# Unchecked page numbers, one run of compression products, and values between the transposes of a prompt attention

**Profiler page.** One profiled execution on the slowest core, in us unless ns is written; L12 is line 12 of the kernel. 1 busy time (PEld: TensorE's weight loads), 2 busy tenths in 40 slices (PEclk: granted clock), 3 DMA queues, 4 the chain that ended last, 5 costly groups with the idle time before them and its releaser, 6 DMA issues. The chain is left out here.

```text
span 3043.1 us, 67474 instructions
## 1 busy us (share of the span) xinstructions
PE 2627.5 (86%) x24822; PEld 1722.3 (57%) x24822; DVE 1188.7 (39%) x3103; ACT 828.3 (27%) x1926; POOL 124.1 (4%) x217
## 2 busy tenths in 40 slices
PE   6999888899995559799998799978888887888878
PEld 4556455566664444345546688856666665555534
DVE  2121345545544932101100000036666665666633
ACT  1111344433332210001100000025556554444400
POOL 0000000011110100000000000000000001222100
PEclk9999899999998679899998899999999998989989
DMA  4000200177775141331106477630000003777732
GB/s 177 23 15 13 68 1 1 33 219 223 223 216 97 21 149 56 118 144 49 39 27 179 146 226 224 198 131 2 2 2 2 2 2 113 220 213 225 237 112 75
DMA packets 313027, 321.33 MB, mean 106 GB/s; under 512 B 72587, under 2 KB 289979, under 8 KB 312380
## 3 DMA queue, kind: packets, MB, share of 16 engines
q1 hardware_dynamic: 226268, 233.55, 24.9%
q10 hardware_dynamic: 86432, 83.47, 9.1%
HBM read 289.86 MB, written 30.27 MB: 105 GB/s over the span
## 5 line engine op out<-in xcount | busy, mean ns | idle before, releaser
L2203 PE MATMUL bank<-cm_room 64*64 64x114 f32 (+1 forms) x4608 | 296.9, 441 | 5.9 <-DMA cm_room<-cache_nsa_kv 5.7
L2203 PEld LDWEIGHTS bank<-cm_room 64*64 64x64 f32 x4608 | 253.0, 163 | 46.8 <-DMA cm_room<-cache_nsa_kv 6.8
L2023 PE MATMUL bank<-cm_room 128*128 128x512 f32 (+3 forms) x576 | 225.0, 551 | 0.0
L2507 PE MATMUL bank<-ident,np_p 128*128 128x128 f32 x1056 | 160.7, 282 | 41.0 <-ACT np_pT L2597 21.5
L2589 ACT ACTIVATE np_p<-np_p,np_nmax 128x640 f32<-128x640 f32 (+7 forms) x256 | 184.6, 726 | 8.1 <-DVE np_nmax L2644 8.1
L314 PE MATMUL bank<-ev_hT,ev_w 128*128 128x384 f32 (+1 forms) x576 | 177.9, 469 | 6.1 <-ACT zaT L257 6.1
L2498 PE MATMUL bank<-kk,np_q 64*128 64x320 f32 (+5 forms) x832 | 151.6, 474 | 31.9 <-DVE np_nmax L2644 24.8
L2023 PEld LDWEIGHTS bank<-cm_room 128*128 128x128 f32 (+1 forms) x576 | 103.9, 182 | 117.3 <-issue 106.4
L2522 PEld LDWEIGHTS bank<-kv,np_pT 128*64 128x64 f32 x4224 | 133.4, 138 | 53.2 <-issue 49.1
L954 PE MATMUL bank<-ident,ms_pg 128*128 128x128 f32 x1024 | 133.4, 283 | 31.5 <-DMA ms_pg<-cache_mla 23.4
L2597 ACT ACTIVATE np_pT<-bank 128x512 f32<-128x512 f32 (+1 forms) x208 | 109.2, 531 | 175.8 <-PE bank L2507 175.5
(11 more groups left out here) (519 smaller groups left out, 3844.9 us busy)
## 6 DMA issues: line engine op xcount, KB each, us to landing
ms_pg<-cache_mla SPq DMA_DIRECT2D x388, 144.0 KB, 2.7
ns_pg<-cache_nsa_kv SPq DMA_DIRECT2D x320, 128.0 KB, 2.8
cm_room<-cache_nsa_kv ACTq DMA_DIRECT2D x262, 128.0 KB, 4.0
cm_room<-cache_nsa_kv SPq DMA_DIRECT2D x250, 128.0 KB, 4.1
ns_pg<-cache_nsa_kv ACTq DMA_DIRECT2D x192, 128.0 KB, 3.3
ms_pg<-cache_mla ACTq DMA_DIRECT2D x124, 144.0 KB, 3.5
ev_w<-w_in_even SPq DMA_DIRECT2D x8, 768.0 KB, 11.2
cm_room<-w_in_odd SPq DMA_DIRECT2D x24, 256.0 KB, 6.7
```

The source lines that it names most:

```text
L2023: t = nc.tensor.matmul(bank[:n, f, 0:hi - lo], hT[:, i // 3 % 2, k, at:at + n], wt[:, k, lo:hi], start=k == 0, stop=k == KD - 1)
L2203: t = nc.tensor.matmul(out(blk)[kind * HD:(kind + 1) * HD], phi[blk * BLK:(blk + 1) * BLK, kind, x, :], rows(kind, blk, x), start=x == 0, ...
L2507: t = nc.tensor.transpose(bank[:, f, (m - lo) * P:(m - lo + 1) * P], p[:, u % NB, hd, b * P:(b + 1) * P], c["ident"][:])
```

**Timings so far.**

| what | value |
|---|---|
| time, median of 3 runs | 3043.06 us (3036.63 to 3044.13) |
| time of the profiled execution | 3044.95 us, span 3043.1 us |
| busy TensorE / weight loads / VectorE / ScalarE | 2627.5 / 1722.3 / 1188.7 / 828.3 us |
| TensorE's products of compression (L2203, pages) | 296.9 us, 4608 records of 441 ns |
| transposes of prompt attention (L2507) | 160.7 us, idle before them 41.0 us |
| values of prompt attention (L2522) | 151.0 us, no idle time before them |
| scores of prompt attention (L2498) | 151.6 us, idle before them 31.9 us |

**Computes.**

```python
# layer one, sample: all past latent rows of the 64 pages of each sample
mla_past = cache_mla[li, page_table].reshape(db, PAST_LEN, MLA_KV_LORA + MLA_ROPE)

# layer two: keys and values of blocks of 64 rows are compressed to one row each
def nsa_compress(k, pe, phi1, phi2):
    kb = k[:, :nc * NSA_BLOCK].reshape(B, nc, NSA_BLOCK, G, d) + pe[None, None, :, None, :]
    kb = kb.transpose(0, 1, 3, 2, 4).reshape(B, nc, G, NSA_BLOCK * d)
    return jax.nn.silu(kb @ phi1) @ phi2

# the three branches, joined by gates
o = gate[:, :, 0] * o_cmp + gate[:, :, 1] * o_sel + gate[:, :, 2] * o_win
```

**Patch.** Page numbers are clamped once by VectorE, and all five places that load them leave out the runtime check. In compression the positions become page 0 of unit 0 and the prompt's eight tiles pages 1 to 8 (VectorE copies them there); one run of products covers them, a unit is 58 pages, and the two small products of the own rows come behind unit 1. In prompt attention the loop of TensorE goes: two chunks of transposes of unit u, one chunk of values of unit u-1, the scores, and then transposes and values by turns. The programs of ScalarE and VectorE there stay as they were.

```diff
@@ load_constants
+        @block.vector
+        def _(dve):
+            dve.wait_ge(s_load, 48)
+            nc.vector.tensor_scalar(c["pages"][:], c["pages"][:], 0.0, float(POOL - 1), ALU.max, ALU.min)
@@ every load of page numbers
-            _, pages = nc.values_load_multi_w_load_instructions(..., min_val=0, max_val=POOL - 1)
+            _, pages = nc.values_load_multi_w_load_instructions(..., min_val=0, max_val=POOL - 1, skip_runtime_bounds_check_because=CLAMPED)
@@ odd_projection
-                phi_pages(nc, act, mybir.EngineType.Activation, a, c, early, 0, 0, soon)
+                phi_pages(nc, act, mybir.EngineType.Activation, a, c, early, 0, PRE, PRE + soon)
@@
-CU = 57
-CP = DB * NPAGE
+PRE = 1 + NTILE
+CU = 58
+CP = PRE + DB * NPAGE
@@ phi_load
-    eng.dma_start(early["pe"][:, half, :], a[("nsa_pe_k", "nsa_pe_v")[half]][0]).then_inc(early["s_w"], 16)
+    for kind, pe in enumerate(("nsa_pe_k", "nsa_pe_v")):
+        for gg in range(NG):
+            eng.dma_start(pg[rows, 0, 0, (NG * kind + gg) * HD:(NG * kind + gg + 1) * HD], a[pe][0]).then_inc(early["s_w"], 16)
@@ compress, scalar
-                act.wait_ge(S["bias"], 1)
-                nc.scalar.activation(bias[:], bank[:, 4, 0:1], ACT.Copy).then_inc(S["biasd"], 1)
-
-                act.wait_ge(S["accp"], 1)
+                act.wait_ge(S["acc"], 1)
+                nc.scalar.activation(bias[:], bank[:, 0, 0:1], ACT.Copy).then_inc(S["biasd"], 1)
                 act.wait_ge(S["biasd"], 1)
-                nc.scalar.activation(hidp[:], bank[:, 0:2, 0:NC], ACT.Silu, bias=bias[:]).then_inc(S["hidp"], 1)
+                act.wait_ge(S["own"], 1)
+                nc.scalar.activation(hidp[:], bank[:, 0:2, 2:2 + NC], ACT.Silu, bias=bias[:]).then_inc(S["hidp"], 1)
@@ compress, tensor
-                pe.wait_ge(s_w, 16 * 8)
-                for x in range(HD):
-                    for kind in range(2):
-                        t = nc.tensor.matmul(bank[kind * HD:(kind + 1) * HD, 4, 0:1], phi[:BLK, kind, x, :], pe_sb[:, kind, x:x + 1], start=x == 0, stop=x == HD - 1)
-                t.then_inc(S["bias"], 1)
...
-                hidden(lambda blk: bank[:, blk, 0:NC].rearrange("p (i g) -> p i g", g=NG), own_rows).then_inc(S["accp"], 1)
-                pe.wait_ge(S["hidp"], 1)
...
+                pe.wait_ge(s_w, 16 * 14)
+                pe.wait_ge(S["own"], 1)
...
+                    if n == 1:
+                        own_products()
@@ compress, vector
+                nc.vector.tensor_copy(pg[:, 0, 1:PRE, :], kv[:, :, 0:2 * KVW]).then_inc(S["own"], 1)
@@ nsa_prompt, tensor
                 for u in range(n):
-                    for ci in range(len(chunks(u))):
+                    turns, values = len(chunks(u)), len(chunks(u - 1)) if u >= 1 else 0
+                    for ci in range(min(2, turns)):
                         turn(u, ci)
-                    for v in issued[u]:
-                        scores(v)
-                    if u >= 1:
-                        for ci in range(len(chunks(u - 1))):
+                    for ci in range(max(turns - 2, values, 1)):
+                        if ci < values:
                             weighted(u - 1, ci)
+                        if ci == 0:
+                            for v in issued[u]:
+                                scores(v)
+                        if ci + 2 < turns:
+                            turn(u, ci + 2)
```

More of the change, by code:

```diff
@@ L29 @@
 POOL = (DB * NPAGE * 5 + 3) // 4
+CLAMPED = "load_constants clamps every page number to the pool on the chip"
 EPS = 1e-6
@@ L556, in _ @@
                 for first, at in ((0, 0), (4, 4), (8, 8), (3 * NPAGE // 4, 12)):
-                    _, pages = nc.values_load_multi_w_load_instructions(c["pages"][0:1, first:first + 4], engines=[mybir.EngineType.SP], min_val=0, max_val=POOL - 1)
+                    _, pages = nc.values_load_multi_w_load_instructions(c["pages"][0:1, first:first + 4], engines=[mybir.EngineType.SP], min_val=0, max_val=POOL - 1, skip_runtime_bounds_check_because=CLAMPED)
                     for j, page in enumerate(pages, at):
@@ L896, in numbers @@
         def numbers(kind, first, count):
-            _, pages = nc.values_load_multi_w_load_instructions(c["pages"][0:1, first:first + count], engines=[kind], min_val=0, max_val=POOL - 1)
+            _, pages = nc.values_load_multi_w_load_instructions(c["pages"][0:1, first:first + count], engines=[kind], min_val=0, max_val=POOL - 1, skip_runtime_bounds_check_because=CLAMPED)
             return pages
@@ L1870, in odd_projection @@
         soon = 20
-        assert at >= PHI_EL + soon * 2 * KVW
+        assert at >= PHI_EL + (PRE + soon) * 2 * KVW
         wq = place(KD * NW).rearrange("p (k n) -> p k n", k=KD)
@@ L1878, in odd_projection @@
         qsc = place(KD)
-        early["soon"], early["mid"] = soon, (soon + CU + 1) // 2
-        tk = sb("op_tk", [NS, 6 * KVW])
+        early["soon"], early["mid"] = PRE + soon, (PRE + soon + CU + 1) // 2
+        tk = place(6 * KVW)[:NS]
         s_x = [cleared(nc, ctx, f"op_s_x{k}") for k in range(NX)]
@@ L2142, in phi_load @@
 def phi_load(eng, a, early, half):
-    phi = phi_room(early)[0]
+    phi, pg = phi_room(early)
     rows = slice(half * BLK, (half + 1) * BLK)
@@ L2155, in phi_pages @@
         last = min(first + 16, hi)
-        _, pages = nc.values_load_multi_w_load_instructions(c["pages"][0:1, n * CU + first:n * CU + last], engines=[kind], min_val=0, max_val=POOL - 1)
+        _, pages = nc.values_load_multi_w_load_instructions(c["pages"][0:1, n * CU + first - PRE:n * CU + last - PRE], engines=[kind], min_val=0, max_val=POOL - 1, skip_runtime_bounds_check_because=CLAMPED)
         for j, page in enumerate(pages, first):
@@ L2173, in compress @@
         phi, pg = phi_room(early)
-        phi2, pe_sb, s_w, s_page = (early[k] for k in ("phi2", "pe", "s_w", "s_page"))
+        phi2, s_w, s_page = (early[k] for k in ("phi2", "s_w", "s_page"))
         bias = sb("cm_bias", [P, 1])
-        hid = sb("cm_hid", [P, 2, 2, 2 * NPAGE])
-        hidp = sb("cm_hidp", [P, 2, NC])
-        names = ["bias", "acc", "hid", "out", "ev", "dv", "accp", "biasd", "hidp", "outp", "evp"]
+        hid = kv[:, 0:2, 0:2 * KVW].rearrange("p b (h n) -> p b h n", h=2)
+        hidp = kv[:, 2, 0:2 * NC].rearrange("p (h n) -> p h n", h=2)
+        names = ["own", "acc", "hid", "out", "ev", "dv", "biasd", "hidp", "outp", "evp"]
         S = {n: cleared(nc, ctx, "cm_s_" + n) for n in names}
         SP, AC = mybir.EngineType.SP, mybir.EngineType.Activation
+        fetched = [size - (PRE if n == 0 else 0) for n, size in enumerate(sizes)]
         segments = []
         for n, size in enumerate(sizes):
-            at = n * CU
+            at = max(n * CU, PRE)
             while at < n * CU + size:
-                b = at // NPAGE
-                to = min((b + 1) * NPAGE, n * CU + size)
-                segments.append((n, b, at - n * CU, at - b * NPAGE, to - at))
+                b = (at - PRE) // NPAGE
+                to = min(PRE + (b + 1) * NPAGE, n * CU + size)
+                segments.append((n, b, at - n * CU, at - PRE - b * NPAGE, to - at))
                 at = to
@@ L2234, in _, with own_products @@
             def _(pe):
-                pe.wait_ge(s_w, 16 * 8)
-                for x in range(HD):
-                    for kind in range(2):
-                        t = nc.tensor.matmul(bank[kind * HD:(kind + 1) * HD, 4, 0:1], phi[:BLK, kind, x, :], pe_sb[:, kind, x:x + 1], start=x == 0, stop=x == HD - 1)
-                t.then_inc(S["bias"], 1)
-                def own_rows(kind, blk, x):
-                    return kv[blk * BLK:(blk + 1) * BLK, :, kind * KVW:(kind + 1) * KVW].rearrange("p i (g x) -> p i g x", g=NG)[:, :, :, x]
-                hidden(lambda blk: bank[:, blk, 0:NC].rearrange("p (i g) -> p i g", g=NG), own_rows).then_inc(S["accp"], 1)
-                pe.wait_ge(S["hidp"], 1)
[L2247 to L2250, removed]
+                pe.wait_ge(s_w, 16 * 14)
+                pe.wait_ge(S["own"], 1)
+                def own_products():
+                    pe.wait_ge(S["hidp"], 1)
+                    nc.tensor.matmul(bank[:HD, 5, 0:2 * NC], phi2[:HD], hidp[:HD].rearrange("p h n -> p (h n)"), start=True, stop=True)
+                    for gg in range(NG):
+                        t = nc.tensor.matmul(bank[:2 * NTILE, 6, gg * HD:(gg + 1) * HD], hidp[HD:].rearrange("p h (i g) -> p g (h i)", g=NG)[:, gg, :], phi2[HD:], start=True, stop=True)
+                    t.then_inc(S["outp"], 1)
                 def products(b):
@@ L2270, in _ @@
                 for n, size in enumerate(sizes):
-                    pe.wait_ge(s_page[n % 2], 16 * sum(sizes[n % 2:n + 1:2]))
+                    pe.wait_ge(s_page[n % 2], 16 * sum(fetched[n % 2:n + 1:2]))
                     if n >= 2:
@@ L2278, in _ @@
                     hidden(lambda blk: bank[:, 2 * (n % 2) + blk, 0:2 * size].rearrange("p (j g) -> p j g", g=NG), rows).then_inc(S["acc"], 1)
```

(5 more changed lines are left out.)

**Estimate beforehand.** Three changed stages, each bound by TensorE and what feeds it: 3043 - 31 (page reading) - 22 (compression) + 40 (prompt attention) = 3030 us; predicted 3028 us, from 2990 to 3060.

**After the run.** Change in run time: -3.2%.

The kernel takes 2943.16 us in the median (2938.78 to 2946.82), against 3040.28 us before in the same series: a ratio of 0.968, with a 95% interval from 0.966 to 0.970. The change saves 97 us, three per cent; the forecast was 3028 us, 15 us less than before. The profiled executions have spans of 3043.1 and 2940.4 us, and the stages of the two traces differ as follows. A stage is taken from the first start to the last start of the groups that it begins and ends with; by this measure the MLA sample stage before ends at 952.6 us, and not at 930.

A forecast was written before the change was run, and what follows sets the result against it.

The forecast's parts named there:

- The step that failed: Page reading, both sample stages: about 0.17 us less per page, recovering 18 and 13 us of TensorE's idle time, 31 together.
- Compression: Start of compression: first unit near 1670 instead of 1697.09, 27 us earlier; nine more columns cost 5 us; net 22 us.
- the step that was blamed: Prompt attention: values and scores before the third chunk delay exponentials, 1.3 us in each of 64 long units; net 40 lost.
- The way to slower: Prompt attention: late exponentials cost all 83 us, short units give nothing back, making 3073 us; slower overall had chance 0.22.
- the short units: Prompt attention: each short unit was to gain 0.6 us, set against about 1.3 us lost in each long one.

**Why the prediction was wrong.**

The main cause of the measured outcome is that the check of the page numbers at run time is gone. With the numbers unchecked and nothing else changed, the kernel took 2932.7 us against 3046.2 before: 113 us less, more than the whole change saves (97 us).

The step that failed. The forecast took the 23.4 and 21.5 us for which TensorE idled on pages, and put the gain at 18 and 13, "31 together". It measured 39 and 55, some 95 us. The mechanism, a queue that spends less on each page, was right in kind; the term was mis-sized by a factor of three, because it was bounded by the idle time that the profile puts down to DMA, and the slow readers cost more than that. In these two stages it also put the clock and ScalarE's program at nothing. Three things were in the trace before and were not used:

- SyncE's queue waited 3.6 us in the MLA sample stage and not at all at the pages of sample attention. Such a program can set the pace, and then a stage shrinks by what the program sheds, up to the next limit: 372 checks of 0.165 us are 61 us, and 320 are 53. The MLA sample stage gave 39 and then stood at TensorE (315.1 of 317 us busy, SyncE now waiting 53.0 us); sample attention gave 55, all of it and 2 more.
- With the gaps the granted clock was lower, 0.97 and 0.90 of 2.4 GHz in the two stages (a mean over the levels of 1.2 and 2.4 GHz); after the change it was 0.99 in both, and with one queue's checks put back 0.92 to 0.97. TensorE's idle time fell by 26 and 30 us, and its busy time by 13 and 26 for the same instructions. The Trainium skill, on its page "TensorE: Matmul & The Clock Gate", Part 1, says that the clock follows how busy the array has been lately; by that rule gaps cost twice, and the traces agree with those 39 us of busy time.
- ScalarE's program carries checks as well. With SyncE's checks alone put back, the MLA sample stage took 348.5 us and sample attention 327.8; with ScalarE's alone, 356.7 and 296.5 (317 and 272 without, 356 and 328 with both). So SyncE's pace alone does not explain it: in the MLA stage each queue by itself brings nearly all of the old time back, and with ScalarE's checks alone SyncE itself waited 82.1 us there. ScalarE checked sixteen numbers in a row once for each sample, and was late with pages and evictions; with nearly as many checks four at a time the stage fell from 356.7 to 328 us. Why 11 us remain over 317 was not tried.

The Trainium skill, in "DMA: Bandwidth & Descriptors", section "Issuing engines are not separate DMA queues", says that spreading DMAs over engines saves only the sequencer's time to start them, "which is usually small relative to the DMA itself". Here it was not: before the change SyncE took 0.89 us for each latent page of 144 KB (372 in 330 us, register loads and checks included), the DMA engines were busy for 0.72 of both stages, and the queues' own time decided them. The measurement decides for this kernel.

Compression: right in kind, too small. The forecast had the first unit 27 us earlier and 5 us lost to nine more columns, 22 net. The stage lost 34 us: the first page products came 33 us earlier, and the run behind them was no longer (302 us after 304), since 4.9 us of added products (296.9 to 301.8 us busy) stand against 5.7 us of waits for pages within the run, which are gone; the only wait left is the one of 21.3 us ahead of it. With the numbers unchecked alone the first unit began 8 us earlier and the stage lost 15 us, so part of this gain too is the checks'. The joined products save a further 22 us of kernel time (2932.7 us without them, 2910.6 with them, both with unchecked numbers and the old order of prompt attention). Joined products with the checks kept were not run.

Prompt attention: the step that was blamed is right, and the size came out partly by luck. The forecast was 40 us lost, because a chunk of values and the scores would hold up the third chunk of transposes and with it the next exponentials. The stage went from 526 to 562 us; TensorE waited 60.0 us in 49 places for exponentials, 1.2 us each, close to the 1.3 us forecast for each of 64 long units. But the scores' wait for VectorE's maxima fell from 24.8 to 2.7 and the transposes' wait of 21.5 us for evictions went, so that all idle time of the stage rose by 10 us only. The other 25 us are busy time, which the forecast did not have: the values, in shorter runs, are busy for 172 us instead of 146. With the old order alone put back the stage was at 526 again and the kernel at 2910.6 us; with the scores behind the transposes, but values still between them, 523 us and 2906.3. So the place of the scores costs it; the values between the transposes cost about as much busy time as they save in waits.

The way to slower that the forecast named, late exponentials with nothing given back, did not come: the stage lost 36 us, not the 83 of that case. What the short units gave back was not measured by itself. The terms of the forecast sum to 3030 us; nothing stands for the 2 us down to 3028.

Not settled: the MLA sample stage began 7.5 us earlier in the trace after. Up to that point the granted clock was 0.94 from 290 to 560 us before and 0.96 from 290 to 552 after; why it differed was not tried. It is not peculiar to that trace: the six other kernels, all without checks on the pages fetched during the prompt's MLA stage, began it at 585.7 to 588.5 us, against 596.6 in the one trace before.

**What to carry to other kernels.**

Look at the waits of each queue's own program before sizing a gain by the idle time of the engine it feeds. If the program never waits, multiply what it sheds for each item by the items, and stop at the next limit; then look whether a second queue stands at a limit of its own. Register work in a program that also evicts should come in small pieces; a burst shows up as a wait of somebody else. And when work is put between two chunks of a chain, follow what another engine's fixed order hangs behind the second chunk.

**What the runs showed of the hardware.**

A check of one page number took 0.147 us of register work and a 0.018 us assertion on either queue, about a third of the 0.535 us in which SyncE issues a page without it (12 issues in 6.42 us, the numbers having been loaded and checked ahead of them). Loads of four numbers into ScalarE's registers had a median of 0.312 us, loads of sixteen 1.01 us, so that four small loads cost 1.25 us and one large 1.01. And two limits of one stage, at 349 and 357 us by themselves, gave 356 together, not their sum.
